# A decoder step with attention, convolution and experts: the convolution on VectorE cut by single tiles, the sample rows' convolution moved from GpSimd to VectorE

## Chip, core and metric

The kernel runs on one core of a Trainium2 chip. What is measured is the time of one execution on the device, in microseconds (us). The core has five engines that run side by side, each through its own list of instructions in order: TensorE (PE; its weight loads are listed as PEld), VectorE (DVE), ScalarE (ACT), GpSimd (POOL) and SyncE (SP), which here only starts transfers. They wait for one another by semaphores.

## The reference

One step of a hybrid decoder layer, in float32, for 1024 prompt tokens and 32 sample tokens (8 sequences with 4 tokens each, with 1024 past positions in a paged cache). The width is 1024. What matters here is the convolution:

```python
    glu = ca * jax.nn.sigmoid(cg)
    return q, k, heads(v), glu
...
def conv_module(glu_ext, w, b, ln_g, ln_b):
    y = lax.conv_general_dilated(glu_ext, w[:, None, :].astype(glu_ext.dtype), (1,), 'VALID',
                                 dimension_numbers=('NWC', 'WIO', 'NWC'),
                                 feature_group_count=CONV_CH) + b
    return jax.nn.silu(layernorm(y, ln_g, ln_b))
...
        q, k, v, glu = mix_project(hp, w_in[l], q_norm[l], k_norm[l])
        att = sb_prompt(q, k, v, sb_bias[l])
        glu_ext = jnp.pad(glu, ((0, 0), (CONV_WIDTH - 1, 0), (0, 0)))
        cv = conv_module(glu_ext, conv_w[l], conv_b[l], conv_ln_g[l], conv_ln_b[l])
        xp = xp + g1p * mix_merge(att, cv, w_out[l])
...
        glu_ext = jnp.concatenate([state_conv[l], glu], axis=1)
        cv = conv_module(glu_ext, conv_w[l], conv_b[l], conv_ln_g[l], conv_ln_b[l])
```

It is a causal depthwise convolution of width 31 over 512 channels, then a layer norm over the channels and a swish. Beside it stands stick-breaking attention with 8 heads (sigmoids and cumulative products in place of a softmax), and behind both an output projection, a router and 16 experts.

## The kernel before

**Stages.** First the modulation vectors; then the projection, tile by tile (8 tiles of 128 prompt tokens, then the 32 sample tokens); then attention in 16 cycles of two units each (a unit is a pair of heads and one block of 128 queries); then the merge of attention and convolution, the router, and the experts.

**The projection.** For each tile TensorE multiplies by five chunks of 512 columns (L1648). VectorE's work per tile is a fixed row: the gate product `glu_t` (L2274), the row sums of the squares (L2281, which wait for ScalarE's L1194), a small L2285 whose root GpSimd takes (L915), and the scaling of queries and keys (L2299); after that GpSimd multiplies by the norm weights (L923), and SyncE stores the tile. Between these stand three groups of convolution taps, `conv_part(t, 0)` to `conv_part(t, 2)`: after the gate product, before the scaling, and after it. The gated values, turned so that channels lie on partitions, are kept in `glu_x` (part of the tile `low`); the output is `cvT`, four groups of 128 channels. A tap is one multiply-and-add per channel group (L2253), over **two** tiles, 256 columns. `conv_taps(pair, chs, t0, t1)` does it for two channel groups of a pair; so tiles 0 to 5 are all done in iterations 2 to 7 and just behind them.

**Attention.** Tiles 6 and 7 are convolved in attention: `conv_tap(tap)` does one tap of these 256 columns for the four channel groups (L2410 for tap 0, L2413), and `TAPS_BY` says how many taps are done by the end of each cycle: one each in cycles 0 to 3, two each in cycles 4 to 13, one each in 14 and 15, 26 in all. The last five follow after attention. In each cycle VectorE does three pairs of scans (L2362) and products (L2372), ScalarE the sigmoids (L1237, L1250) and the copies out of the banks (L1260, L1270), TensorE the scores (L1683), the turning of the results and of cached keys (L1711, L1733), and the values (L1723). Odd cycles also have VectorE's work on the sample rows (L2378 to L2388), which TensorE turns in L1757 before it multiplies by the cached values in L1766.

**GpSimd** waits for the last sample values (`glu_s`) and then convolves the sample rows: 31 taps, each over 4 channel groups x 8 sequences x 4 tokens = 128 columns, as a product (L936) and an addition (L938), into `cvT`'s last 32 columns. Then it sums `cvT` over the four channel groups for columns 0 to 511 and for the sample columns (`ln_sum(0)`, `ln_sum(2)`, L945 to L949). TensorE wants these sums at the end of cycle 14 (`ln_mean`), from which VectorE subtracts the mean (L2419); in cycle 15 VectorE sums the squares (L2425), and the copy L2401 lets TensorE's L1875 go.

**The tile `mods`** holds rows of modulation (`mrow`) and of bias until the last is stored to memory by SyncE (L649); `rows_stored` counts these stores.

## Time and profile before

| what | us |
|---|---|
| time, median of 3 runs | 1175.46 (1175.14 to 1179.53) |
| the profiled execution, its own time | 1175.17 |
| its span, first to last instruction | 1173.4 |
| TensorE busy | 1124.7 |
| VectorE busy | 641.4 |
| ScalarE busy | 355.6 |
| GpSimd busy | 254.6 |

All rows come from one profiled execution. A row of a timeline gives the start from the span's beginning, the time covered by the instructions merged in it, the line, the tiles written and read, the count, and in brackets how long the engine sat idle just before and what released it. Instructions of an engine overlap a little: the time from one start to the next is shorter than one's duration. A busy share tells how full an engine is, not whether anyone waits for it.

### The profile page before, as it was taken

To read this page: it belongs to the slowest core of one execution; us is meant where nothing else is said; L and a number is where in the kernel's file an instruction comes from. 1 tells how busy PE (TensorE), PEld (TensorE's weight loads), DVE (VectorE), ACT (ScalarE), POOL (GpSimd) and SP (SyncE) were. 2 spreads that over 40 slices of the span, in tenths; PEclk is the share of its full clock that TensorE was granted. 3 is DMA by queue.
4 is the path that set the end of the run, shared out by engine and by line. 5 is a ranking of instruction groups with operands and counts; after the bars stand their busy time and mean duration, and the time that the engine had idled before them with its cause. 6 is when DMAs were issued, how large, how long until landed. Compare 5 with 4: busy or idle time off the path is not lost.

```text
span 1173.4 us, 19641 instructions
## 1 busy us (share of the span) xinstructions
PE 1124.7 (96%) x6700; PEld 542.7 (46%) x6700; DVE 641.4 (55%) x1271; ACT 355.6 (30%) x738; POOL 254.6 (22%) x305
## 2 busy tenths in 40 slices
PE   6899999999997989999999999999999999999996
PEld 4444444444445666666544444533333333333333
DVE  0010777877889999998985573832223223223222
ACT  2132221222128879898312222110110110110110
POOL 2011202220229910000010010123323323322322
PEclk9999999999999999999999999999999999999998
DMA  9942332133337565555523356699967697877983
GB/s 369 353 138 108 127 125 99 55 99 108 112 90 277 172 205 184 200 183 177 200 90 108 108 173 230 231 373 335 325 218 285 220 347 266 321 244 265 311 311 114
DMA packets 122630, 242.14 MB, mean 206 GB/s; under 512 B 17406, under 2 KB 31870, under 8 KB 121528
## 3 DMA queue, kind: packets, MB, share of 16 engines
q1 hardware_dynamic: 101729, 206.85, 50.2%
q0 software_dynamic: 16848, 29.66, 7.3%
q10 hardware_dynamic: 3984, 4.72, 1.2%
q8 instruction: 42, 0.69, 0.2%
q14 instruction: 27, 0.22, 0.1%
HBM read 371.46 MB, written 38.17 MB: 349 GB/s over the span
## 4 chain that ended last, share of the span: by engine, by line
PE 73%; DVE 9%; issue 5%; DMA 5%; ACT 5%; POOL 1%; SPq 1%; POOLq 0%; DVEq 0%; ACTq 0%
PE bank L2066 19%; PE bank L1648 19%; PE bank L2079 10%; PE bank L1847 7%; PE bank L1628 2%; PE bank L1711 2%; ACT mid L1270 1%; DVE cvT L2253 1%; PE bank L1683 1%; PE bank L2056 1%; DMA mid<-in_w_ada_dram 1%; DMA h_d<-low 1%; ACT big L1237 1%; PE bank L1766 1%; PE bank L1508 1%
## 5 line engine op out<-in xcount | busy, mean ns | idle before, releaser
L2066 PE MATMUL bank<-big,mid 128*64 128x512 f32 x1104 | 247.3, 594 | 0.0
L1648 PE MATMUL bank<-big 128*128 128x512 f32 x560 | 244.5, 594 | 0.1
L1648 PEld LDWEIGHTS bank<-big 128*128 128x128 f32 x560 | 104.8, 190 | 128.1 <-issue 128.1
L2253 DVE SCALAR_TENSOR_TENSOR cvT<-low,cw,cvT 128x256 f32<-128x256 f32 x360 | 156.4, 509 | 0.0
L2066 PEld LDWEIGHTS bank<-big,mid 128*64 128x64 f32 x1104 | 79.4, 137 | 151.3 <-issue 151.3
L2079 PE MATMUL bank<-big,mid 128*64 128x512 f32 x544 | 119.6, 592 | 0.0
L2362 DVE TENSOR_TENSOR_SCAN big<-big 128x513 f32<-128x513 f32 (+4 forms) x96 | 92.5, 1003 | 1.0 <-ACT big L1237 0.3
L1457 ACT ACTIVATE mid<-bank 128x512 f32<-128x512 f32 x17 | 10.2, 597 | 267.7 <-PE bank L2072 267.7
L915 POOL TENSOR_TENSOR st<-st,mhalf 128x16 f32<-128x16 f32 (+1 forms) x9 | 25.2, 2802 | 245.3 <-DVE st L2285 236.2
L2079 PEld LDWEIGHTS bank<-big,mid 128*64 128x64 f32 x544 | 39.1, 137 | 77.7 <-issue 77.7
L2968 DVE TENSOR_TENSOR mid<-bank,low 128x512 f32<-128x512 f32 x34 | 21.9, 685 | 95.9 <-PE bank L2079 95.9
L1031 POOL DMA_INDIRECT out_dram<-low,o_col x18 | 19.9, 1107 | 193.5 <-DVE low L2972 184.6
L1847 PE MATMUL bank<-mid,big 128*128 128x512 f32 x128 | 58.1, 596 | 0.0
L1847 PE MATMUL bank<-mid,cvT 128*128 128x512 f32 x128 | 58.1, 601 | 0.0
L1711 PE MATMUL bank<-identf,big 128*128 128x128 f32 x288 | 44.5, 283 | 9.8 <-ACT mid L1270 5.1
L1237 ACT ACTIVATE big<-bank,nbb 128x512 f32<-128x512 f32 (+3 forms) x96 | 51.1, 594 | 6.6 <-PE bank L1683 3.6
L2372 DVE TENSOR_TENSOR big<-big 128x512 f32<-128x512 f32 (+3 forms) x96 | 52.4, 583 | 0.2
L1250 ACT ACTIVATE big<-bank,bb 128x512 f32<-128x512 f32 (+3 forms) x96 | 52.1, 618 | 0.0
L2413 DVE SCALAR_TENSOR_TENSOR cvT<-low,cw,cvT 128x256 f32<-128x256 f32 x120 | 50.3, 485 | 0.0
L2905 DVE COPY mid<-bank 128x512 f32<-128x512 f32 x19 | 13.1, 691 | 67.8 <-PE bank L2056 64.0
L1120 ACT ACTIVATE big<-bank,low 128x128 f32<-128x128 f32 x64 | 23.3, 464 | 86.1 <-PE bank L1547 56.1
L1683 PE MATMUL bank<-big 64*128 64x512 f32 (+3 forms) x192 | 44.0, 535 | 2.1 <-ACT big L1250 1.6
(461 smaller groups left out, 1432.8 us busy)
## 6 DMA issues: line engine op xcount, KB each, us to landing
big<-in_w_gate_dram SPq DMA_DIRECT2D x74, 1024.0 KB
big<-in_w_up_dram SPq DMA_DIRECT2D x72, 1024.0 KB
big<-in_w_down_dram SPq DMA_DIRECT2D x72, 1024.0 KB
low<-in_w_ada_dram SPq DMA_DIRECT2D x32, 512.0 KB, 6.2
low<-in_cache_v_dram SPq DMA_DIRECT2D x64, 256.0 KB
big<-in_w_in_dram SPq DMA_DIRECT2D x8, 1280.0 KB, 17.3
mid<-in_w_ada_dram SPq DMA_DIRECT2D x8, 1024.0 KB, 13.5
xt<-in_x_prompt_dram SPq DMA_DIRECT2D x16, 512.0 KB, 5.9
```

Of the source, the lines that this page charges most:

```text
L1237: nc.scalar.activation(keep[w][h][:, first:first + n], bank[:, 2 * (i % 2) + h, 0:n], ACT.Sigmoid, scale=-(HD ** -0.5), bias=nbb[:, 2 * pa ...
L1250: nc.scalar.activation(sig[w][h][:, b0 * P:b1 * P], bank[:, 2 * (i % 2) + h, 0:n], ACT.Sigmoid, scale=HD ** -0.5, bias=bb[:, 2 * pair + h: ...
L1648: mm = pe.matmul(bank[:, 4 if cc == 2 else cc, :], hT[:, s, k, :], w_in_sb[:, k, cc * 512:(cc + 1) * 512], start=(k == 0), stop=(k == KD - 1))
L1683: mm = pe.matmul(bank[:, 2 * (i % 2) + h, 0:n], stage[64 * h:64 * h + 64, s, 0, qb * P:(qb + 1) * P], stage[64 * h:64 * h + 64, s, 1, b0 * ...
L1711: mm = pe.transpose(bank[:, TURN_BANK["a", 2 * i + h], (kb - b0) * P:(kb - b0 + 1) * P], sig[u % 2][h][:, kb * P:(kb + 1) * P], identf[:, :])
L1847: mm = pe.matmul(bank[:, 2 * (t % 2) + cc, :], cat[:, k % NPAIR, t * P:(t + 1) * P], w_out_sb[:, k, cc * 512:(cc + 1) * 512], start=(k == ...
L2066: mm = pe.matmul(bank[half, 2 * s + w, :], xgT[:, s, k, half], held[x][:, k, :], start=(k == 0), stop=(k == KD - 1))
L2079: mm = pe.matmul(bank[half, 6 + w, :], actT[:, s, k, half], wd_sb[:, x, k, w * 512:(w + 1) * 512], start=(k == 0), stop=(k == KF - 1))
L2253: c.put(V.scalar_tensor_tensor(out, src, cw[:, ch, tap:tap + 1], out, ALU.mult, ALU.add))
L2362: V.tensor_tensor_scan(kept, kept, kept, 1.0, ALU.mult, ALU.bypass).then_inc(S["scan_done"], 1)
L2372: V.tensor_tensor(sig[w][h][:, b0 * P:b1 * P], sig[w][h][:, b0 * P:b1 * P], keep[w][h][:, first + b0 * P:first + b1 * P], ALU.mult).then_i ...
L2413: c.put(V.scalar_tensor_tensor(out, x, cw[:, ch, tap:tap + 1], out, ALU.mult, ALU.add))
```

## The change

The change has four pieces, three of them on VectorE.

1. In the projection `conv_taps(first, tiles, t0, t1)` works on one tile or two, always for all four channel groups, and a table `CONV_PARTS` names what each of the three groups of taps in an iteration does. Tiles 0 and 1 are still done as a pair. Tiles 2 to 5 begin one tile at a time (128 columns, 12 or 17 taps), and end as pairs. Tile 6 gets taps 0 to 13 here, alone.
2. In attention `conv_tap` does taps 0 to 13 for tile 7 alone (128 columns), and taps 14 to 30 for both tiles. The table of cycles becomes 0, 2, 2, 2, 2, 2, 4, 7, 9, 12, 14, 16, 18, 20, 22, 24, 26: two taps in cycle 0, none in 1 to 4, then two or three, and two each in cycles 14 and 15.
3. The convolution of the sample rows leaves GpSimd. VectorE does it in four lots, one per token of the four, in cycles 1 to 4: a product of 4 x 8 x 31 = 992 elements into `mods` and a sum over the 31 taps; the last lot adds the bias and raises `smp_conv`. The first lot waits for the stores of the rows that lay in `mods`.
4. GpSimd waits for `smp_conv` before its sums over the channels.

```diff
-            c.put(pool.tensor_tensor(y_smp, glu_s[:, :, :, 0:DS], per_channel(0), ALU.mult))
-            for tap in range(1, CW):
-                c.put(pool.tensor_tensor(t_smp, glu_s[:, :, :, tap:tap + DS], per_channel(tap), ALU.mult))
-                c.wait()
-                c.put(pool.tensor_tensor(y_smp, y_smp, t_smp, ALU.add))
-                c.wait()
-            c.put(pool.tensor_tensor(y_smp, y_smp, per_channel(CW), ALU.add))
...
-            c.wait()
+            pool.wait_ge(S["smp_conv"], 1)
             ln_sum(0)
...
-            def conv_taps(pair, chs, t0, t1):
-
-                n0 = pair * 2 * P
+            def conv_taps(first, tiles, t0, t1):
+
+                n0, n = first * P, tiles * P
                 if t0 == 0:
-                    dve.wait_ge(S["glu_sb"], 2 * pair + 2)
+                    dve.wait_ge(S["glu_sb"], first + tiles)
...
+            CONV_PARTS = {(2, 0): [(0, 2, 0, 6)], (2, 1): [(0, 2, 6, 8)], (2, 2): [(0, 2, 8, 19)],
...
+                          (7, 0): [(4, 2, 25, CW), (6, 1, 0, 7)], (7, 1): [], (7, 2): [(6, 1, 7, 10)]}
+            AHEAD = 14
...
-            conv_taps(NTP // 2 - 2, (2, 3), LATE_TAP, CW)
+            conv_taps(NTP - 2, 1, 10, AHEAD)
...
-                n0 = SEQ - 2 * P
+                n0 = SEQ - P if tap < AHEAD else SEQ - 2 * P
...
+            def conv_sample(n):
+
+                if n == 0:
+                    dve.wait_ge(S["glu_sb"], NT)
+                    for stored in rows_stored:
+                        dve.wait_ge(stored, 8 * NLATE)
+                c.put(V.tensor_tensor(weighed, glu_s[:, :, :, n:n + CW],
+                                      cw[:, :, 0:CW].unsqueeze(2).broadcast_to([P, NCH, DB, CW]), ALU.mult))
+                c.wait()
+                c.put(V.tensor_reduce(y_smp[:, :, :, n], weighed, AX_X, ALU.add))
+                c.wait()
+                if n == DS - 1:
+                    V.tensor_tensor(y_smp, y_smp, cw[:, :, CW:CW + 1].unsqueeze(3).broadcast_to([P, NCH, DB, DS]),
+                                    ALU.add).then_inc(S["smp_conv"], 1)
+
+            TAPS_BY = (0, 2, 2, 2, 2, 2, 4, 7, 9, 12, 14, 16, 18, 20, 22, 24, CW - 5)
...
+                if cy in SMP_AT:
+                    conv_sample(SMP_AT.index(cy))
```

How this moves VectorE's instructions is shown at three places. The names are the program's tiles: `mid` holds gate values, queries and keys, `st` small statistics, `low` the turned gated values, `cw` the tap weights, `big` attention's buffers. The first place is VectorE's list around the end of the projection, from the scaling of tile 6 to the row sums of tile 7, before the change:

```order
L2299 TENSOR_TENSOR mid<-bank,st 128x1024
L2253 SCALAR_TENSOR_TENSOR cvT<-low,cw,cvT 128x256 x22
L2274 TENSOR_TENSOR mid<-bank,mid 128x512
L2250 TENSOR_SCALAR cvT<-low,cw 128x256 x2
L2253 SCALAR_TENSOR_TENSOR cvT<-low,cw,cvT 128x256 x42
L2281 TENSOR_REDUCE st<-mid 128x16
```

The same stretch of VectorE's list after it (one late-row instruction and others outside it are unchanged):

```order
L2289 TENSOR_TENSOR mid<-bank,st 128x1024
L2240 SCALAR_TENSOR_TENSOR cvT<-low,cw,cvT 128x128 x16
L2240 SCALAR_TENSOR_TENSOR cvT<-low,cw,cvT 128x256 x32
L2264 TENSOR_TENSOR mid<-bank,mid 128x512
L2240 SCALAR_TENSOR_TENSOR cvT<-low,cw,cvT 128x256 x24
L2237 TENSOR_SCALAR cvT<-low,cw 128x128 x4
L2240 SCALAR_TENSOR_TENSOR cvT<-low,cw,cvT 128x128 x24
L2271 TENSOR_REDUCE st<-mid 128x16
```

Between the scaling and the gate product 48 instructions stand for 22, between the gate product and the row sums 52 for 44, more than half of them half as wide.

The second place is VectorE's list at the end of cycle 1, before the change:

```order
L2362 SCALAR_TENSOR_TENSOR big<-big 128x256 x2
L2372 TENSOR_TENSOR big<-big 128x256 x2
L2413 SCALAR_TENSOR_TENSOR cvT<-low,cw,cvT 128x256 x4
L2362 SCALAR_TENSOR_TENSOR big<-big 128x256 x2
```

And after it, on VectorE at the same place (the scans are L2352 there, the products L2362):

```order
L2352 SCALAR_TENSOR_TENSOR big<-big 128x256 x2
L2362 TENSOR_TENSOR big<-big 128x256 x2
L2428 TENSOR_TENSOR mods<-low,cw 128x992
L2431 TENSOR_REDUCE cvT<-mods 128x4x8
L2352 SCALAR_TENSOR_TENSOR big<-big 128x256 x2
```

A lot of two wide instructions has taken the place of a tap.

The third place is VectorE's list in cycle 15 and just behind it, before the change:

```order
L2425 TENSOR_REDUCE big<-big 128x512
L2413 SCALAR_TENSOR_TENSOR cvT<-low,cw,cvT 128x256 x4
L2401 COPY big<-bank 64x4x4 x2
L2413 SCALAR_TENSOR_TENSOR cvT<-low,cw,cvT 128x256 x4
L2469 TENSOR_SCALAR st<-bank 128x4
```

And after it, again on VectorE:

```order
L2415 TENSOR_REDUCE big<-big 128x512
L2403 SCALAR_TENSOR_TENSOR cvT<-low,cw,cvT 128x256 x8
L2391 COPY big<-bank 64x4x4 x2
L2403 SCALAR_TENSOR_TENSOR cvT<-low,cw,cvT 128x256 x4
L2480 TENSOR_SCALAR st<-bank 128x4
```

Eight tap instructions stand ahead of the copy in place of four.

## Rows read from the trace of the kernel before

**Rows 1.** The page: busy us (share of the span) xinstructions, by engine.
```profile
PE 1124.7 (96%) x6700; PEld 542.7 (46%) x6700; DVE 641.4 (55%) x1271; ACT 355.6 (30%) x738; POOL 254.6 (22%) x305
```

**Rows 2.** Windows: span; PE, PEld, DVE, ACT, POOL busy (xcount), clock, DMA, GB/s.
```profile
120.00:338.00 218.00, 218.00 (x779) 102.74 (x781) 171.18 (x390) 45.97 (x90) 33.69 (x16) 1.00 0.29 98
...
378.00:404.00 26.00, 24.79 (x290) 16.87 (x289) 25.18 (x42) 22.61 (x54) 23.88 (x28) 1.00 0.50 164
404.00:433.00 29.00, 25.90 (x293) 18.35 (x292) 28.77 (x47) 23.14 (x53) 11.71 (x12) 0.94 0.60 201
433.00:459.00 26.00, 24.79 (x290) 16.86 (x289) 25.75 (x53) 22.50 (x53) 0.00 (x0) 1.00 0.49 164
```

**Rows 3.** Timeline, DVE, projection: start, us, engine, line, tile, count [idle <- releaser].
```profile
259.61 10.89 DVE L2253 SCALAR_TENSOR_TENSOR cvT<-low,cw,cvT 128x256 f32<-128x256 f32 x22
...
292.37 1.22 DVE L2281 TENSOR_REDUCE st<-mid 128x16 f32<-128x1024 f32 x1 [2.81 <-ACT mid L1194]
...
298.20 10.89 DVE L2253 SCALAR_TENSOR_TENSOR cvT<-low,cw,cvT 128x256 f32<-128x256 f32 x22
...
315.86 16.70 DVE L2253 SCALAR_TENSOR_TENSOR cvT<-low,cw,cvT 128x256 f32<-128x256 f32 x42
332.67 1.22 DVE L2281 TENSOR_REDUCE st<-mid 128x16 f32<-128x1024 f32 x1
```

**Rows 4.** Timelines of GpSimd, TensorE and the sync queue, start of attention.
```profile
338.42 2.55 POOL L923 TENSOR_TENSOR mid<-mid,qkw 128x1024 f32<-128x1024 f32 x1 [1.34 <-DVE mid L2299]
...
349.57 1.13 PE L1683 MATMUL bank<-big 64*128 64x512 f32 x4 [0.51 <-DMA big<-out_dram]
...
358.85 0.56 SPq L649 DMA_DIRECT2D g_d<-mods  x1
```

**Rows 5.** Groups by form: line, tiles, shapes, count; busy us, mean ns; idle.
```profile
L2413 DVE SCALAR_TENSOR_TENSOR cvT<-low,cw,cvT 128x256 f32<-128x256 f32 x84 | 34.1, 472 | 0.0
...
L2372 DVE TENSOR_TENSOR big<-big 128x256 f32<-128x256 f32 x12 | 4.3, 397 | 0.0
...
L2372 DVE TENSOR_TENSOR big<-big 128x128 f32<-128x128 f32 x12 | 2.9, 278 | 0.0
...
L2754 DVE SCALAR_TENSOR_TENSOR mid<-mid 128x144 f32<-128x144 f32 x1 | 0.3, 308 | 0.0
```

**Rows 6.** Timeline, PE, attention: L1766's starts and two waits for DVE.
```profile
372.63 0.44 PE L1757 MATMUL bank<-identf,big 128*128 128x128 f32 x2 [2.31 <-DVE big L2388]
...
378.44 1.96 PE L1766 MATMUL bank<-low,big 128*32 128x128 f32 x64
...
404.21 1.96 PE L1766 MATMUL bank<-low,big 128*32 128x128 f32 x64
...
414.66 1.64 PE L1711 MATMUL bank<-identf,big 128*128 128x128 f32 x8 [2.01 <-DVE big L2372]
...
433.57 1.96 PE L1766 MATMUL bank<-low,big 128*32 128x128 f32 x64
...
459.35 1.96 PE L1766 MATMUL bank<-low,big 128*32 128x128 f32 x64
```

**Rows 7.** Timelines, attention: scans with and without GpSimd's work; L2388 and L1757.
```profile
351.62 3.05 DVE L2362 TENSOR_TENSOR_SCAN big<-big 128x512 f32<-128x512 f32 x2
...
408.54 4.46 DVE L2362 TENSOR_TENSOR_SCAN big<-big 128x512 f32<-128x512 f32 x2
...
461.67 2.32 DVE L2362 TENSOR_TENSOR_SCAN big<-big 128x512 f32<-128x512 f32 x2
...
477.28 0.49 DVE L2388 SCALAR_TENSOR_TENSOR big<-big 128x260 f32<-128x260 f32 x1
...
478.38 0.39 PE L1757 MATMUL bank<-identf,big 128*128 128x128 f32 x2
```

**Rows 8.** Timelines of DVE and PE, last two cycles.
```profile
551.68 2.29 DVE L2419 TENSOR_TENSOR cvT<-cvT,bank 128x2048 f32<-128x2048 f32 x1 [3.02 <-PE bank L1782]
...
569.78 1.02 PE L1875 MATMUL bank<-mean_of,big 128*128 128x1 f32 x8 [0.27 <-DVE big L2401]
```

More of the change, by code:

```diff
@@ L2238, in _ @@
             var_x(1)
-            def conv_taps(pair, chs, t0, t1):
-                n0 = pair * 2 * P
+            def conv_taps(first, tiles, t0, t1):
+                n0, n = first * P, tiles * P
                 if t0 == 0:
-                    dve.wait_ge(S["glu_sb"], 2 * pair + 2)
+                    dve.wait_ge(S["glu_sb"], first + tiles)
                 for tap in range(t0, t1):
-                    for ch in chs:
-                        out = cvT[:, ch, n0:n0 + 2 * P]
-                        src = glu_x[:, ch, n0 + tap:n0 + tap + 2 * P]
+                    for ch in range(NCH):
+                        out = cvT[:, ch, n0:n0 + n]
+                        src = glu_x[:, ch, n0 + tap:n0 + tap + n]
                         if tap == 0:
```

28 lines of the change are left out of this document (13 added, 15 removed).

## The prediction

> **What bounds the kernel now.** I read the page first: TensorE is busy 96% of the span, VectorE 55% [rows 1]. Such a share is an average over stages, so the table of windows comes next [rows 2]. In the projection (120 to 338 us) TensorE never rests and VectorE is busy 171 of 218 us: it has room there. In attention (352 to about 565 us) VectorE is busy nearly all the time, and TensorE nearly as much: 25.75 and 24.79 of 26 us in the window from 433. Two engines are full together, so the table can't say which of them sets the pace. That is read from a marker that returns every second cycle, the start of the sample values' product, L1766 [rows 6]: 378.44, 404.21, 433.57, 459.35. The steps are 25.77, 29.36 and 25.78 us. From 378 to 404 VectorE did one tap per cycle and GpSimd was busy 23.9 of 26 us; from 433 to 459 it did two taps per cycle and GpSimd nothing. **The step is the same to 0.01 us under two quite different loads of VectorE**, and TensorE shows the same 290 instructions and 24.79 busy us in both windows [rows 2]. So there TensorE with its round trips over ScalarE sets the pace, and 25.8 is its floor. VectorE decides only where TensorE waits for it by name: at 372.63 (2.31 us) and at 414.66 (2.01 us) [rows 6]. After 570 TensorE leads again.
>
> **Part 1, the price of a half-wide tap.** A tap of 256 columns starts 0.396 us after the one before: 42 in 16.70 us, less one duration of 0.47, over 41 [rows 3, 5]. No tap of 128 columns is in the trace. The nearest rows are the products of L2372: 397 ns at 256 columns, 278 at 128, so half the width takes off 119 ns; one column per cycle would take off 133 (the scans and L2372 at larger widths are near that). That makes 0.396 - 0.119 = 0.277 to 0.263 us. From above I bound it at 0.308, the duration of an operation of the same kind with 144 columns [rows 5], from below at 0.26. I take **0.27**. The Trainium skill (VectorE: DVE Perf Modes, section "The TRN2 errata") speaks against such splitting: each instruction that reads SBUF pays a fixed extra, measured there as about 150 cycles, and tiles of 512 elements or more are advised. By its figure a half tap would cost (128 + 150)/0.96 = 290 ns, an estimate from that page, and the start of attention below would come about 5 us late in place of 2.5; the 278 ns of L2372 as a duration is near it, but its starts lie closer together than its duration, so the trace is on the cheaper side.
>
> **Part 2, the projection.** Full taps fall from 372 to 256 instructions, and 288 half ones come: 256 x 0.396 + 288 x 0.27 = 179 us in place of 147. Most of these 32 us go into idle time of VectorE, if they lie where it is idle. Per tile there are two stretches that can hold taps: from the gate product (L2274) to the row sums (L2281), which wait for ScalarE's squares, and from the scaling (L2299) to the next gate product. GpSimd's product L923 runs in the second and takes time from VectorE: 22 taps took 10.89 us where 22 x 0.396 + 0.07 = 8.79 are due, so 2.1 us are lost each time [rows 3]. With that the second stretch overruns in tiles 2 to 6 and the next gate product comes 3 to 5.5 us late, which nobody notices, as TensorE wants it only in its next tile, some 15 us or more later; the first stretch is shortened to match. Counted through, tiles 3, 4 and 5 end the first stretch 1.2, 2.3 and 1.4 us before the squares. From tile 5 in numbers: the second stretch starts at 259.61, 68 half taps take 18.4, plus 2.1: 280.1. Gate product 0.6, late rows 0.35, 40 half taps 10.8: 291.85, still ahead of 292.37 where the row sums began [rows 3]. Second stretch of tile 6: 298.20 + 16 x 0.27 + 32 x 0.396 + 2.1 = 317.3. Tile 7: 317.9 + 24 x 0.396 + 28 x 0.27 = 335.0 in place of 332.67. Here no slack is left, since VectorE already was the last to arrive there. So the row sums of tile 7 are **2.4 us late**, and behind them hang the root on GpSimd, L2299, L923 (338.42), the three loads on the sync queue and the first scores of attention at 349.57, which waited for that load [rows 4]. The small rows behind (12 and 16 half taps in place of 8 and 10 full ones) add 0.1 us. **Term: +2.5 us.** At 0.26 per half tap it is +1.8; at 0.30 tile 6 too is late for its squares, and it is +7.
>
> **Part 3, GpSimd's sample convolution goes.** Its 62 instructions (352 to 408 us) take VectorE's time as L923 does. In cycle 0 this makes up most of VectorE's lateness: its first two scans took 3.05 us where the same two take 2.32 at 461.67 [rows 7]. That ratio over the 21 us from 351.6 to L2388's end at 372.6 gives 5 us; I take 4. TensorE can use no more than its wait of 2.31 us at 372.63. **Term: -2.3.** From 378 to 404 nothing is gained, as shown. Then the step to 433.57 is 3.6 to 4.0 us above the floor (25.77 or 25.35, which alternate): at 408.54 two scans took 4.46 us where the same two take 2.32 at 461.67 [rows 7], TensorE waited 2.01, and its granted clock is 0.94 over that window of 29 us [rows 2], which is some 3.5 us at 1.2 in place of 2.4 GHz, right behind that wait. Much of this is the channel sum on GpSimd (L945 to L949, 408.4 to 416.5), not the convolution. It is not removed but moved: it now waits for the fourth lot and runs at the end of cycle 4, some 9 us later. **Term for the gone wait and dip: -4.0.** What it costs in its new place: it will lie on the scans of cycle 5 and the chain that ends in L2388. In cycle 9, the same cycle of a later pair, VectorE ends that chain at 477.77 and TensorE takes it up at 478.38 [rows 7]: 0.6 us to spare. Against it stands the loss of 4.46 - 2.32 = 2.1 us. **Term: +1.5**; 0 if VectorE is ahead by then (it has 0.8 us less to do in each of cycles 1 to 4 than the later cycles), 3.9 if the clock dips again.
>
> **Part 4, VectorE in attention.** Taken out: 56 full taps become half ones, 56 x 0.126 = 7.1 us. Put in: four lots, each a product of 992 elements and a sum of the same (a sum of 1024 takes 1.22 us [rows 3]), so 4 x 2.45 + 0.3 = 10 us. Per cycle it has 2.4 us of this work in cycles 1 to 4, then 2.1 to 3.2: never above the 3.2 that cycles 5 to 13 hid before. Worth nothing at the floor, and costing nothing. Its new wait in cycle 1, for the stored rows, holds back the scans behind it; that store is issued at 358.85 [rows 4] and VectorE arrives at 375 or later, 16 us behind it; the loads before the first scores needed about 6 [rows 4], so it is free.
>
> **Part 5, the last cycle.** The tap table now leaves two taps for cycle 15 where one stood. They lie between the sum L2425 and the copy L2401, for which TensorE waited 0.27 us at 569.78 [rows 8]. Four more full taps: 4 x 0.396 = 1.6, all of it seen. **Term: +1.6.** The tap added in cycle 14 lies ahead of a wait of 3.02 us for the mean [rows 8] and is hidden.
>
> **Sum.** 2.5 - 2.3 - 4.0 + 1.5 + 1.6 = -0.7 us. The profiled execution took 1175.17 us (span 1173.4, so 1.8 around it), 0.3 below the median of 1175.46. Forecast: **1174.5 us**. The rest of the kernel is only moved in time.
>
> **Rivals.** (a) *VectorE does set attention*, as its 97 to 99% suggest. Then all its work counts: -7.1 for the taps, +10 for the lots, and the gone disturbance of 6 to 10 us, about -5; the terms of parts 3 and 5 fall away, +2.5 stays: 1172.5, and 1169 if all ends are good. For it: TensorE's waits at 372 and 414. Against it: equal steps of 25.77 and 25.78. (b) *Slower: the half taps cost 0.31 us or more.* The place is tiles 6 and 7. At 0.31 the same count gives row sums 1.1 us late in tile 4, 3.9 in tile 6 and 8.5 in tile 7; with -3.2 from the rest that is 1180.5, at 0.33 it is 13.8 late and 1186. Against it: that L2372's and the scans' widths all scale by about one cycle per column. (c) *The channel sum is fully hidden in its new place*: 1173.0. (d) *The dip of the clock comes back*, in cycle 5 or at 570 where TensorE now rests 1.9 us: 2 to 4 us more, 1177 to 1179.
>
> **Chances.** Forecast with its own bounds (1172.5 to 1177) 0.50, (a) 0.12, (b) 0.12, (c) 0.12, (d) 0.14. The range that holds 8 in 10: 1170.0 to 1181.5. Half a per cent, 5.9 us, is about what a measurement of this kernel can tell from no change. Below 1169.6: half of (a)'s best end, 0.06. Above 1181.3: most of (b), 0.10. Between: 0.84.
>
> **What would show it.** Half taps: duration near 345 ns and starts 0.27 us apart. Row sums of tile 7 near 335, first scores near 352. L1766 first near 378.6, then steps of 25.8, 26.9 to 27.3 (with the moved sum), 25.8. Lots of 2.4 us. A wait of TensorE of about 1.9 us before L1875's product. The forecast is wrong if the steps fall below 25.3 us (then VectorE was the bound), or if tile 6's row sums are late (then the half tap costs more).

## The result, and the profile after

The changed kernel takes **1179.45 us** in the median (1177.61 to 1181.44, 8 runs), the one before 1175.3 beside it (1173.34 to 1179.53, 8 runs): a ratio of 1.0033, 95% interval 1.002 to 1.0047. It is slower by a third of a per cent; the forecast was 1174.5. The profiled execution after took 1177.95 us with a span of 1176.2, the one before 1175.17 and 1173.4, so the two traces differ by 2.8 us and the medians by 4.15.

The page of the kernel after, busy time by engine and the clock row of the 40 slices:

```profile
PE 1126.7 (96%) x6700; PEld 543.2 (46%) x6700; DVE 661.9 (56%) x1452; ACT 356.2 (30%) x738; POOL 201.3 (17%) x243
...
PEclk9999999999998999999999999999999999999998
```

GpSimd has lost 53 us and VectorE gained 20 [rows 1], as meant. Apart from the last, one slice of the clock shows an 8, the thirteenth, from 353 to 382 us: attention's first cycles.

The timeline of VectorE after, in the projection and behind it (line numbers are 10 to 13 lower than before; L2240 is the tap, L2271 the row sums, L2352 the scans):

```profile
262.23 16.88 DVE L2240 SCALAR_TENSOR_TENSOR cvT<-low,cw,cvT 128x128 f32<-128x128 f32 x64
...
280.99 9.53 DVE L2240 SCALAR_TENSOR_TENSOR cvT<-low,cw,cvT 128x128 f32<-128x128 f32 x36
291.90 1.22 DVE L2271 TENSOR_REDUCE st<-mid 128x16 f32<-128x1024 f32 x1 [1.38 <-ACT mid L1181]
...
334.18 1.22 DVE L2271 TENSOR_REDUCE st<-mid 128x16 f32<-128x1024 f32 x1
...
370.40 1.81 DVE L2352 TENSOR_TENSOR_SCAN big<-big 128x384 f32<-128x384 f32 x2 [3.91 <-ACT big L1224]
```

Half taps start 0.262 us apart (16.88 less one duration of 0.36, over 63). The row sums of tile 6 (291.90) still wait 1.38 us for ScalarE, so nothing is late there. Those of tile 7 come at 334.18 where they came at 332.67 [rows 3]; since this execution began 0.47 us earlier (the gate product of tile 2 starts at 119.17, before at 119.64), they are 1.98 us late.

GpSimd and the sync queue after, at the start of attention:

```profile
339.93 2.41 POOL L923 TENSOR_TENSOR mid<-mid,qkw 128x1024 f32<-128x1024 f32 x1 [1.34 <-DVE mid L2289]
342.37 0.36 SPq L608 DMA_DIRECT2D out_dram<-mid  x1
342.78 1.58 SPq L610 DMA_DIRECT2D out_dram<-mid  x1
...
345.92 0.43 SPq L631 DMA_DIRECT2D big<-out_dram  x1
```

The same issue (L610) took 0.43 us before, at 341.40. This holds the loads behind it back by another 1.15 us. It is no single case: in all seven traces of this study with the half taps and the late row sums, one of the three stores in a row takes 1.13 to 1.58 us to issue; in the eight others, which have the old taps or ten taps ahead, none takes more than 0.79. Two of these eight are late by 2.6 us and show 0.79 and 0.43, so lateness alone is not the reason, which stays open.

The timeline of TensorE after (L1670 scores, L1720 and L1698 turns, L1733 the sample rows' scores, L1753 the sample values' product that serves as marker, L1744 the turned sample rows, L1862 and L1834 the tail):

```profile
352.27 1.13 PE L1670 MATMUL bank<-big 64*128 64x512 f32 x4 [3.68 <-DMA big<-out_dram]
...
358.08 1.94 PE L1720 MATMUL bank<-identf,big 128*128 128x128 f32 x8 [0.46 <-ACT qTs L1152]
...
361.72 1.92 PE L1698 MATMUL bank<-identf,big 128*128 128x128 f32 x8
...
369.19 1.93 PE L1733 MATMUL bank<-mid,xt 128*32 128x256 f32 x32
...
381.92 1.95 PE L1753 MATMUL bank<-low,big 128*32 128x128 f32 x64
...
393.38 1.12 PE L1698 MATMUL bank<-identf,big 128*128 128x128 f32 x8 [0.34 <-ACT mid L1257]
...
407.68 1.95 PE L1753 MATMUL bank<-low,big 128*32 128x128 f32 x64
...
428.35 0.44 PE L1744 MATMUL bank<-identf,big 128*128 128x128 f32 x2 [1.48 <-DVE big L2378]
...
434.16 1.96 PE L1753 MATMUL bank<-low,big 128*32 128x128 f32 x64
...
459.93 1.95 PE L1753 MATMUL bank<-low,big 128*32 128x128 f32 x64
...
571.93 1.02 PE L1862 MATMUL bank<-mean_of,big 128*128 128x1 f32 x8 [1.83 <-DVE big L2391]
```

The windows of TensorE after, start of attention (span; PE busy, count; granted clock; DMA share; GB/s):

```profile
350.00:352.00 2.00, 0.00 (x0) 1.00 1.11 335
352.00:354.00 2.00, 1.73 (x8) 0.86 0.49 144
354.00:356.00 2.00, 1.67 (x4) 0.50 0.84 290
356.00:358.00 2.00, 1.55 (x8) 0.50 0.92 285
358.00:360.00 2.00, 1.92 (x10) 0.50 0.99 346
360.00:362.00 2.00, 2.00 (x9) 0.50 0.50 170
362.00:364.00 2.00, 2.00 (x12) 0.58 0.29 66
364.00:366.00 2.00, 1.65 (x13) 1.00 0.96 324
```

The rest of TensorE ahead of the first scores has grown from 0.51 us [rows 4] to 3.68, and behind it stand about 10 us in which the granted clock is 0.50, which is 1.2 in place of 2.4 GHz. Eight turns take 1.92 us there and 1.12 at 393.38. VectorE, which had been the late one in this cycle, now waits 3.91 us at 370.40 for sigmoids, which ScalarE does only behind its copies of what was turned there. Further on all is near the forecast: the steps of the marker are 25.76, 26.48 and 25.77 us in place of 25.77, 29.36 and 25.78 [rows 6] (26.9 to 27.3 was the forecast for the second), with a wait of 1.48 us in the second, and the wait at the tail is 1.83 in place of 0.27 [rows 8].

**Cycle 0 in two parts.** One more row of the kernel before, its scores of the sample rows:

```profile
363.87 1.93 PE L1746 MATMUL bank<-mid,xt 128*32 128x256 f32 x32
```

From the first scores to this product took 14.30 us before (363.87 less 349.57) and 16.92 after (369.19 less 352.27); from there to the marker 14.57 before, with the wait of 2.31 in it [rows 6], and 12.73 after, with no wait for VectorE. So cycle 0 gained 1.8 us by the wait that is gone and lost 2.6 in the stretch at the low clock.

**Stages.** So that executions can be laid side by side, the span is cut at five events of the trace, and the differences of their start times are listed for all kernels of this study, which the next section tells of one by one. *Start*: from tile 2's gate product to the first scores. *Cycle 0*: to the first marker. *Cycles*: to the eighth marker. *Tail*: to the product that waits for VectorE's copy (L1862). *Behind*: to the next product of this kind. What lies ahead of these stages took 118.9 to 122.2 us and what lies behind them 558.2 to 562.3, in all 15 traces, with no code changed there and no order by kernel; two single traces can therefore differ by some us for no reason, and the stages say more than the spans.

| kernel | median us | start | cycle 0 | cycles | tail | behind |
|---|---|---|---|---|---|---|
| before | 1175.3 to 1175.7 | 229.93 | 28.87 | 182.85 | 8.49 | 44.05 |
| after | 1179.45 | 233.10 | 29.65 | 179.96 | 10.05 | 44.05 |
| a_fill | 1179.28 | 232.63 | 27.83 | 180.08 | 10.06 | 45.74 |
| a_fill2 | 1178.41 | 232.89 | 30.27 | 180.08 | 10.05 | 44.05 |
| a_tail1 | 1176.32 | 232.64 | 30.44 | 179.97 | 8.48 | 44.05 |
| a_fill_tail1 | 1174.28 | 232.37 | 26.95 | 180.61 | 8.47 | 44.06 |
| a_sum_early | 1177.62 | 233.14 | 28.09 | 178.98 | 10.06 | 45.75 |
| a_ahead10 | 1174.35 | 229.36 | 28.30 | 180.44 | 10.05 | 45.74 |
| a_ahead10_tail1 | 1171.24 | 229.35 | 27.93 | 180.46 | 8.48 | 44.05 |
| a_ahead10_best | 1170.07 | 229.35 | 28.50 | 178.84 | 8.46 | 44.04 |
| b_late | 1178.51 | 232.99 | 30.04 | 182.09 | 8.46 | 44.05 |
| b_late_fill | 1180.26 | 232.59 | 30.25 | 182.84 | 8.46 | 44.04 |
| b_tail2 | 1177.68 | 230.12 | 30.25 | 181.86 | 10.05 | 44.04 |
| s_split | 1181.05 | 232.55 | 31.66 | 178.98 | 10.06 | 45.75 |
| l_lots | 1177.02 | 229.85 | 27.27 | 186.81 | 8.47 | 44.04 |

Names with a begin at the kernel after, those with b at the one before. Before against after: +3.17, +0.78, -2.89, +1.56 and 0.00, together +2.62 of the 2.8 us.

### The profile page after: what moved, and what is told of

Same layout as the page of the kernel before. It is cut to its first block, busy times and chain, and to the rows that moved or that the text cites. A ratio compares the mean times of both kernels' runs of the same rounds, so it can differ in the third digit from the quotient of the medians.

```text
span 1176.2 us, 19764 instructions
## 1 busy us (share of the span) xinstructions
PE 1126.7 (96%) x6700; PEld 543.2 (46%) x6700; DVE 661.9 (56%) x1452; ACT 356.2 (30%) x738; POOL 201.3 (17%) x243
## 4 chain that ended last, share of the span: by engine, by line
PE 72%; DVE 10%; ACT 5%; issue 5%; DMA 5%; SPq 1%; POOL 1%; ACTq 0%; POOLq 0%; DVEq 0%
PE bank L2053 19%; PE bank L1635 17%; PE bank L2066 10%; PE bank L1834 7%; DVE cvT L2240 3%; PE bank L1698 2%; PE bank L1615 2%; PE bank L1670 2%; ACT mid L1257 1%; ACT big L1224 1%; PE bank L2043 1%; PE bank L1720 1%; DMA h_d<-low 1%; DMA mid<-in_w_ada_dram 1%; PE bank L1710 1%
## 5 line engine op out<-in xcount | busy, mean ns | idle before, releaser
L2240 DVE SCALAR_TENSOR_TENSOR cvT<-low,cw,cvT 128x128 f32<-128x128 f32 (+1 forms) x520 | 182.1, 425 | 0.0
L2352 DVE TENSOR_TENSOR_SCAN big<-big 128x513 f32<-128x513 f32 (+4 forms) x96 | 87.4, 951 | 10.3 <-ACT big L1224 9.8
L1444 ACT ACTIVATE mid<-bank 128x512 f32<-128x512 f32 x17 | 10.2, 598 | 268.3 <-PE bank L2059 268.3
L1834 PE MATMUL bank<-mid,big 128*128 128x512 f32 x128 | 58.1, 597 | 0.0
L1834 PE MATMUL bank<-mid,cvT 128*128 128x512 f32 x128 | 58.1, 601 | 0.0
L1698 PE MATMUL bank<-identf,big 128*128 128x128 f32 x288 | 45.0, 285 | 7.9 <-ACT mid L1257 5.1
L1670 PE MATMUL bank<-big 64*128 64x512 f32 (+3 forms) x192 | 46.0, 557 | 4.1 <-DMA big<-out_dram 3.7
L2362 DVE TENSOR_TENSOR big<-big 128x512 f32<-128x512 f32 (+3 forms) x96 | 49.3, 552 | 0.2
L2961 DVE TENSOR_TENSOR xt<-xt,bank 128x512 f32<-128x512 f32 x18 | 12.4, 687 | 61.3 <-ACT xt L1427 49.4
```

What stands on the lines that cost most here:

```text
L1670: mm = pe.matmul(bank[:, 2 * (i % 2) + h, 0:n], stage[64 * h:64 * h + 64, s, 0, qb * P:(qb + 1) * P], stage[64 * h:64 * h + 64, s, 1, b0 * ...
L1698: mm = pe.transpose(bank[:, TURN_BANK["a", 2 * i + h], (kb - b0) * P:(kb - b0 + 1) * P], sig[u % 2][h][:, kb * P:(kb + 1) * P], identf[:, :])
L1834: mm = pe.matmul(bank[:, 2 * (t % 2) + cc, :], cat[:, k % NPAIR, t * P:(t + 1) * P], w_out_sb[:, k, cc * 512:(cc + 1) * 512], start=(k == ...
L2240: c.put(V.scalar_tensor_tensor(out, src, cw[:, ch, tap:tap + 1], out, ALU.mult, ALU.add))
L2352: V.tensor_tensor_scan(kept, kept, kept, 1.0, ALU.mult, ALU.bypass).then_inc(S["scan_done"], 1)
L2362: V.tensor_tensor(sig[w][h][:, b0 * P:b1 * P], sig[w][h][:, b0 * P:b1 * P], keep[w][h][:, first + b0 * P:first + b1 * P], ALU.mult).then_i ...
```

## The experiments

The theory after the result, **C**: the late row sums open a rest of TensorE ahead of the first scores, the clock falls behind it, and so the wait that the change removes from cycle 0 is paid again there. The rival **L**: only the lateness counts, or VectorE's load in attention, and the clock is a bystander.

**Fillers in the rest (a_fill).** The kernel after, and TensorE turns a constant 24 times into a bank that the first scores overwrite.

```diff
             pe.wait_ge(S["qk_sq"], NTP)
+            for _ in range(24):
+                pe.transpose(bank[:, 0, 0:P], identf[:, :], identf[:, :])
             scores(0)
```

> The changed kernel with 24 turns of the identity (128 columns each, about 0.13 us apart, 3.1 us in all) put on TensorE between its last work of the projection and the first scores of attention, where it rested 3.68 us and the granted clock then stood at half (1.2 in place of 2.4 GHz) from about 353.7 to 363.6 us. Theory C (the clock dip is what my sum left out): the clock stays at 2.4 GHz, the first scores still start near 352.3, the first marker (start of the sample values' product in cycle 1) comes 26.6 us behind them in place of 29.65, at 378.8 to 379.5, and the time falls by 2.5 to 3.1 us, to 1176.5. Rival D (the first cycle is long for another reason: transfers that land late, ScalarE or page loads): marker stays at 381.9 and the time at 1179.5.

Measured: 1179.28 us (5 runs), ratio to before 1.0033, interval 1.002 to 1.0046: no gain in the time, where C wanted 1176.5. In the trace cycle 0 is 1.8 us shorter (27.83; the clock shows one short dip only), and the tail has something new. Windows of TensorE and its timeline in this kernel:

```profile
572.00:576.00 4.00, 4.00 (x7) 0.58 0.37 119
```

```profile
569.73 1.02 PE L1864 MATMUL bank<-mean_of,big 128*128 128x1 f32 x8 [1.83 <-DVE big L2393]
570.61 5.38 PE L1836 MATMUL bank<-mid,big 128*128 128x512 f32 x8
```

Behind the wait of 1.83 us the clock falls here too, and eight products take 5.38 us; the same eight took 3.68 in the kernel after, at full clock. The difference of 1.70 us is the whole difference in the column *behind* (45.74 against 44.05). What cycle 0 gained in this trace the tail gave back.

**The late start alone (b_late).** The kernel before, with eight small products on VectorE ahead of tile 7's row sums.

```diff
+                if t == NTP - 1:
+                    for _ in range(8):
+                        c.wait()
+                        c.put(V.tensor_tensor(row_no[:, :], identf[:, :], identf[:, :], ALU.mult))
                 dve.wait_ge(S["qk_sq"], t + 1)
```

> The kernel before, with eight dependent products of 128 columns on VectorE (about 0.33 us each, 2.6 us) ahead of the row sums of tile 7, and nothing else changed. It measures the price of lateness by itself. Theory C: first scores 2.6 us later (352.2), a rest of TensorE of about 3.2 us before them and half the clock behind it for about 10 us; the dip costs 2 to 3 us on top in cycle 0, less what VectorE's wait there (2.31 us) hides of it; total 3 to 5 us slower, about 1179. Rival D: just the 2.6 us, 1177.9.

Measured: 1178.51 us (7 runs), ratio 1.0027 (1.0016 to 1.0038). TensorE's first scores, and the windows behind them:

```profile
355.23 1.39 PE L1683 MATMUL bank<-big 64*128 64x512 f32 x4 [3.56 <-DMA big<-out_dram]
```

```profile
356.00:360.00 4.00, 3.60 (x12) 0.50 0.79 224
360.00:364.00 4.00, 3.54 (x16) 0.50 0.89 309
```

A delay of 2.6 us of one engine, put into the kernel before, brings the same rest, the same dip and most of the loss: the start is 3.06 us later, cycle 0 1.2 longer. The time itself, 3.1 us above the kernel before, lies between the two numbers expected (1179 with a price for the dip, 1177.9 without) and doesn't decide between them. In the trace the first part of cycle 0 takes 16.97 us, 2.7 more than before, and TensorE's wait for VectorE behind it has shrunk from 2.31 to 0.81: this kernel hides 1.5 us of the dip.

**The half taps and the tap table alone (s_split).** The kernel after, with the sample rows' convolution on GpSimd as before and no lots on VectorE.

```diff
+            c.put(pool.tensor_tensor(y_smp, glu_s[:, :, :, 0:DS], per_channel(0), ALU.mult))
+            for tap in range(1, CW):
...
-            pool.wait_ge(S["smp_conv"], 1)
+            c.wait()
             ln_sum(0)
...
-                if cy in SMP_AT:
-                    conv_sample(SMP_AT.index(cy))
```

> The other half of the change alone: the convolution by single tiles in the projection, 14 taps of tile 6 there, the new tables of taps, but the sample convolution on GpSimd as before. Row sums of tile 7 near 334.2 to 335, first scores near 352, clock dip behind them. VectorE is disturbed by GpSimd again in cycles 0 to 3. Theory: start +2.7, cycle 0 a little longer by the dip but TensorE then waits less for VectorE's L2388 chain (one of the two hides the other, +0 to +1), the step to 433 between floor and 29.4 (VectorE has no taps in cycles 1 to 4, so it is ahead: wait and dip there gone, -3 to -4), tail +1.6. Total +0.5 to +2.5, 1176.8. If the split itself were the loss, 1179 or more.

Measured: 1181.05 us (6 runs), ratio 1.0047 (1.0035 to 1.0059), the slowest of all; the forecast of 1176.8 was missed by 4.3 us. Cycle 0 is 31.66 us: the clock is low behind the late start, and with GpSimd at work beside it VectorE lets TensorE wait 2.44 us at 378.79, behind which the clock falls again. But the *cycles* take 178.98, and TensorE waits nowhere for VectorE between 404 and 440: the wait and the dip of before in cycle 4 are gone **although GpSimd does all its old work**. The lighter tap table is enough for that, without the move of the convolution; the move alone, with the old table and without the lots, was not run. The tail of this trace has the dip as well:

```profile
575.18 1.02 PE L1876 MATMUL bank<-mean_of,big 128*128 128x1 f32 x8 [1.84 <-DVE big L2405]
576.07 5.38 PE L1848 MATMUL bank<-mid,big 128*128 128x512 f32 x8
```

**The lots alone (l_lots).** The kernel before, with its taps and tap table, and the four lots on VectorE.

```diff
-            c.put(pool.tensor_tensor(y_smp, y_smp, per_channel(CW), ALU.add))
...
-            c.wait()
+            pool.wait_ge(S["smp_conv"], 1)
             ln_sum(0)
...
+                if cy in SMP_AT:
+                    conv_sample(SMP_AT.index(cy))
```

> The kernel before with only the sample convolution moved (four lots on VectorE in cycles 1 to 4, GpSimd waits for them); the projection and the taps stay as before, full width, one per cycle in cycles 0 to 3. First scores stay at 349.6 with no dip. Theory of the floor (VectorE only counts where TensorE waits for it): first marker at 376.1 (the 2.31 us wait gone), step to the second 25.8 to 26.8 (VectorE has 4.0 us of extra work per cycle there, 0.8 more than later cycles hide), step to the third 27 to 28.5 (5.6 us of work in cycle 4 and the channel sum in cycle 5), then the floor; no term at the tail. Total 2.5 to 5 us faster than before, 1171.5. Rival A (VectorE sets the pace): lots cost 10, the disturbance gives back 6 to 10, so 1175 to 1179.

Measured: 1177.02 us (12 runs), ratio 1.0017 (1.0006 to 1.0029), where the theory of the floor wanted 1171.5; the number lies in the range of the other one, that VectorE sets the pace. Cycle 0 is 27.27 us, 1.6 less than before: so much the removal gives there where the start is on time. Then comes a row that nobody had foreseen, on TensorE in cycle 5:

```profile
428.28 0.69 PE L1743 MATMUL bank<-identf,big 128*128 128x128 f32 x2 [6.17 <-DVE big L2374]
...
436.12 1.96 PE L1752 MATMUL bank<-low,big 128*32 128x128 f32 x64
```

Full taps and lots together are too much for VectorE in cycles 1 to 5: the lateness adds up and is collected at one place, with the clock at 0.61 from 428 to 434. The slack that the expectation counted on is not there. The other marker steps are still at the floor (25.80 and 25.79 us to either side of this one), so VectorE's load counts through this one wait. The two pieces of the change need each other: the table pays for the lots.

**One tap in the last cycle (a_tail1), and with fillers (a_fill_tail1).**

```diff
-            TAPS_BY = (0, 2, 2, 2, 2, 2, 4, 7, 9, 12, 14, 16, 18, 20, 22, 24, CW - 5)
+            TAPS_BY = (0, 2, 2, 2, 2, 2, 4, 7, 9, 12, 14, 16, 18, 20, 23, 25, CW - 5)
```

> The changed kernel with one tap in cycle 15, as before the change, and three in cycle 14 in place of two. If the only price in the last cycle is four more taps ahead of the copy that TensorE waits for: that wait falls from 1.83 to about 0.3 us and the time by 1.6 us, to about 1177.8. If the rest of 1.8 us also brings a clock dip in the fused product behind it in some executions (seen in the kernel with fillers, 1.7 us), up to 3.3 us, about 1176.5. If the tail has no part in the loss: 1179.4.

> The changed kernel with both: 24 small products on TensorE ahead of the first scores, and one tap in cycle 15. If the clock dip in cycle 0 and the one at the tail stand for the missing time: first sample values' product 2.3 us earlier, no dip behind the copy, 2.3 + 1.6 + up to 1.7 less than the changed kernel, 1174 to 1175.5. If the fillers only move time (as their run alone, 1179.3, could be read): about 1177.8, as with one tap in cycle 15 alone.

The tap that leaves cycle 15 goes to cycle 13 by this edit (20 to 23), not to cycle 14 as was expected. Measured: a_tail1 1176.32 us (12 runs), ratio 1.0003 (0.9989 to 1.0017), 3.1 less than after. With fillers 1174.28 (12 runs), ratio 0.9979 (0.9968 to 0.9989), 2.0 less than a_tail1 and 5.0 less than a_fill. The tail stage is back at 8.48. The start of attention with fillers, TensorE:

```profile
348.80 2.78 PE L1775 MATMUL bank<-identf 128*128 128x128 f32 x24
351.90 1.13 PE L1670 MATMUL bank<-big 64*128 64x512 f32 x4 [0.32 <-DMA big<-out_dram]
...
378.85 1.95 PE L1753 MATMUL bank<-low,big 128*32 128x128 f32 x64
```

The granted clock is 1.00 from 350 to 380, and cycle 0 takes 26.95 us: the forecast had 26.6 (378.6 less 352). With it down cycle 0 is 29.65 or, in a_tail1, 30.44.

**Row sums on time (a_ahead10).** Ten taps of tile 6 ahead of attention in place of fourteen, so that 16 half taps leave the list in front of tile 7's row sums.

```diff
-                          (7, 0): [(4, 2, 25, CW), (6, 1, 0, 7)], (7, 1): [], (7, 2): [(6, 1, 7, 10)]}
-            AHEAD = 14
+                          (7, 0): [(4, 2, 25, CW), (6, 1, 0, 3)], (7, 1): [], (7, 2): [(6, 1, 3, 6)]}
+            AHEAD = 10
...
-            conv_taps(NTP - 2, 1, 10, AHEAD)
+            conv_taps(NTP - 2, 1, 6, AHEAD)
```

> The changed kernel with ten taps of tile 6 done ahead of attention in place of fourteen: 16 half taps fewer in front of tile 7's row sums, 16 full taps in place of half ones in attention. If the loss is the late start with the clock dip that follows it: row sums 2 to 4 us earlier, TensorE's rest ahead of the first scores about 0.5 us, no granted clock below 0.9 in cycle 0, first sample values' product 3.5 to 4.5 us earlier, time 1175 to 1176. If only the lateness itself counts: 2.3 us earlier, 1177. If VectorE's load in attention decides: the 2.1 us of added work show in cycles 5 to 7, about 1179.5 or more.

Measured: 1174.35 us (12 runs), ratio 0.9991 (0.9978 to 1.0004), 5.1 less than after. The start is 3.7 us shorter, cycle 0 1.35. The 2.1 us of taps that moved into attention hardly show: *cycles* is 180.44 against 179.96. Nor is every dip tied to a late start: here TensorE doesn't rest ahead of the first scores at all, and still its clock falls for 3.4 us from 354.02, behind a wait of 1.40 us for ScalarE that all traces without the long rest have.

**All together (a_ahead10_tail1, a_ahead10_best).** The last kernel with one tap in cycle 15; and in "best" GpSimd's sum over columns 0 to 511, which doesn't need the sample rows, also goes ahead of the wait.

```diff
-            pool.wait_ge(S["smp_conv"], 1)
             ln_sum(0)
+            pool.wait_ge(S["smp_conv"], 1)
             ln_sum(2)
```

> The changed kernel with ten taps of tile 6 ahead of attention and one tap in cycle 15; GpSimd's channel sum stays behind the fourth lot. If the four terms add up (ten taps alone: 1174.35; with all: 1170.07): 1174.35 less 1.6 to 3.3 for the tail is 1171.0 to 1172.8, with a wait of 1.5 us in cycle 5. If the early channel sum and not the tail made most of the last step: near 1174.

> The last one with one tap in cycle 15 as well, and with GpSimd's sum over columns 0 to 511 ahead of its wait for the sample rows. If all four named terms are right (late start and its dip 4 us, wait in cycle 5 1.5 us, wait at the tail 1.6 us, dip behind it up to 1.7): 1170.5 to 1172.5, below both kernels. If the sum for the channels costs its old wait and dip in cycle 4 again: 4 us more, 1174.5 to 1176.5.

Measured: 1171.24 us (6 runs), ratio 0.9955 (0.9939 to 0.9971), and **1170.07 us** (6 runs), ratio 0.9953 (0.9938 to 0.9967). Both beat the kernel before by half a per cent; that the last edit adds anything in this kernel is not shown (0.9953 against 0.9955). Page and timeline of "best":

```profile
PE 1120.7 (96%) x6700; PEld 540.0 (46%) x6700; DVE 661.0 (57%) x1436; ACT 355.8 (30%) x738; POOL 201.8 (17%) x243
```

```profile
330.42 1.22 DVE L2271 TENSOR_REDUCE st<-mid 128x16 f32<-128x1024 f32 x1 [0.62 <-ACT mid L1181]
...
348.46 1.13 PE L1670 MATMUL bank<-big 64*128 64x512 f32 x4
...
428.08 1.96 PE L1753 MATMUL bank<-low,big 128*32 128x128 f32 x64
...
564.26 1.02 PE L1862 MATMUL bank<-mean_of,big 128*128 128x1 f32 x8 [0.24 <-DVE big L2391]
```

The row sums wait for ScalarE again, the first scores for nothing, and the copy for 0.24 us. TensorE is busy 6.0 us less than in the kernel after with the same 6700 instructions; the 10.2 us at half the clock in cycle 0, which are gone, account for up to 5.1 of them. But cycle 0 is 28.50 us in this trace, against 27.93 in a_ahead10_tail1, which has all but the early sum: VectorE makes TensorE wait 1.12 us at 371.14.

**The early channel sum alone (a_sum_early).** The kernel after with that last edit only.

> The changed kernel with GpSimd's sum over columns 0 to 511 ahead of its wait for the sample rows, so that it runs in cycle 0 and not in cycle 4 to 5. If the wait of 1.48 us in cycle 5 comes from that sum alone: that wait gone, its step 25.3, time 1.5 us less, about 1177.9. If the sum costs as much in cycle 0, where VectorE's scans lie beside it: first sample values' product 1 to 2 us later and 1179.5.

Measured: 1177.62 us (12 runs), ratio 1.0022 (1.001 to 1.0034), 1.8 less than after; the two intervals overlap, so the time alone doesn't show the gain. In the trace the wait in cycle 5 is gone and its step is 25.36 us in place of 26.48: 1.1 us, which is the whole gain in *cycles* (178.98). Cycle 0 is 28.09, 1.6 less than after, for another reason: TensorE rests 3.71 us ahead of the first scores, as in the kernel after, but the clock is low for 3.4 us only, from 352.26, where it was low for 10.2.

**Lateness without the rest (b_late_fill).** b_late, with the 24 fillers.

> The kernel before, with tile 7's row sums held back by 2.6 us and 24 small products on TensorE in the rest that this makes ahead of the first scores. The delay alone gave 1178.51, its first sample values' product 30.0 us after the first scores against 28.9. If the clock dip is a price of its own beside the lateness: granted clock 1.0 ahead of the scores, first sample values' product about 2 us nearer to them, 1176 to 1177. If only the lateness counts: 1178.5 as without the fillers.

Measured: 1180.26 us (8 runs), ratio 1.0039 (1.0025 to 1.0053): no gain. The rest is filled, the clock is up at the start, and the first part of cycle 0 takes 14.31 us in place of 16.97. But cycle 0 is 30.25 us all the same, because another wait has taken over on TensorE:

```profile
374.78 0.44 PE L1757 MATMUL bank<-identf,big 128*128 128x128 f32 x2 [2.13 <-DVE big L2394]
```

In the kernel before GpSimd slows VectorE in this cycle, and TensorE waits for VectorE in any case; a dip at the start shortens that wait, to 0.81 us in b_late. That is one half of the 2.9 us which the second part has lost against b_late. The other is that the clock falls behind this wait too, for 3.4 us from 375.36. b_tail2, the kernel before up to this point, has the same in its trace:

```profile
363.88 1.93 PE L1746 MATMUL bank<-mid,xt 128*32 128x256 f32 x32
...
372.46 0.44 PE L1757 MATMUL bank<-identf,big 128*128 128x128 f32 x2 [2.14 <-DVE big L2388]
```

```profile
374.00:376.00 2.00, 2.00 (x10) 0.50 1.08 362
```

Its second part takes 15.94 us, in the kernel before 14.57 with no dip behind the wait of 2.31. So C was wrong in the time of this kernel: half of the first dip is covered there, and where it is taken away a second one can follow. In the kernel after the cover is gone, since that is what the change removed.

**The tail taken apart (a_fill2, b_tail2).** a_fill with 15 more fillers in the rest at the tail, where the copy stays late; and the kernel before with one tap moved from cycle 14 to cycle 15.

```diff
             def ln_var(j):
+                if j == 0:
+                    for _ in range(15):
+                        pe.transpose(bank[:, 1, 0:P], identf[:, :], identf[:, :])
```

```diff
             TAPS_BY = [max(cy, min(2 * cy - 4, CYCLES + cy - 6)) for cy in range(CYCLES + 1)]
+            TAPS_BY[CYCLES - 1] -= 1
```

> The changed kernel with 24 small products on TensorE ahead of the first scores, as in the run that gave 1179.28, and 15 more in its rest at the tail, ahead of the product that waits for VectorE's copy; two taps stay in cycle 15. If a clock dip behind that rest has a price of its own: the wait for VectorE shrinks to about 0.2 us in the row with the copy as late as ever, granted clock 1.0 from 568 to 584, and the time is 1.7 us or more below 1179.3, at most 1177.6. If the 1.8 us of lateness are all there is: 1179.3 again, and only one tap in cycle 15 helps.

> The kernel before with one tap moved from cycle 14 to cycle 15, the tail of the change by itself. By the sum of the prediction: TensorE's wait for the copy 1.8 us in place of 0.27 and 1.6 us more, 1176.9. If a clock dip follows that rest: up to 3.3 us more, 1178.6. If the tail is covered by something else in the kernel before: 1175.3.

Measured: a_fill2 1178.41 us (12 runs), ratio 1.0019 (1.0009 to 1.003), 0.9 less than a_fill, not the 1.7; b_tail2 1177.68 (12 runs), ratio 1.002 (1.0011 to 1.0029), so 2.0 us for the moved tap, between the two numbers expected. TensorE at the tail, a_fill2:

```profile
574.14 1.02 PE L1867 MATMUL bank<-mean_of,big 128*128 128x1 f32 x8 [0.19 <-DVE big L2396]
575.03 3.68 PE L1836 MATMUL bank<-mid,big 128*128 128x512 f32 x8
```

The same in b_tail2:

```profile
571.73 1.02 PE L1875 MATMUL bank<-mean_of,big 128*128 128x1 f32 x8 [1.82 <-DVE big L2401]
572.62 3.68 PE L1847 MATMUL bank<-mid,big 128*128 128x512 f32 x8
```

So the dip behind this rest comes in some executions only: in four of the six traces in which the rest stands unfilled (a_fill, s_split, a_sum_early, a_ahead10; not in after and b_tail2), and in none of the nine others, where the wait is about 0.25 us or filled. At 1.70 us each that makes 1.1 on average, and with the wait of 1.57 the tail costs 2.7. Three pairs of medians that differ by this tap alone say 3.1, 3.1 and 2.0 us; a_fill against a_fill_tail1 says 5.0, which is more than the traces explain.

Cycle 0 of a_fill2 shows what else happens there. It takes 30.27 us in spite of the fillers, all of it lost in the second part (the first took 14.31), with this row of TensorE and this window behind it:

```profile
377.55 0.66 PE L1720 MATMUL bank<-identf,big 128*128 128x128 f32 x4 [1.30 <-DMA big<-in_cache_k_dram]
```

```profile
378.00:380.00 2.00, 2.00 (x11) 0.54 1.08 363
```

A load of cached keys came late, and the clock fell behind that.

**The price of a dip.** The first part of cycle 0, from the first scores to the sample rows' scores, was measured in all 15 traces; beside it stands how long the granted clock was 0.50 within it.

| low clock, us | first part of cycle 0, us | traces |
|---|---|---|
| 0 | 14.29 to 14.32 | before, a_fill2, a_fill_tail1, a_ahead10_tail1, b_late_fill, b_tail2, l_lots |
| 0 | 15.12 | a_ahead10_best |
| 3.4 | 15.32 to 15.44 | a_fill, a_sum_early, a_ahead10 |
| 6.8 | 15.42 | s_split |
| 10.2 | 16.92, 16.97 | after, b_late |
| 12.3 | 17.94 | a_tail1 |

With the clock up this part is the same in the kernel before and in the changed one, save for the one trace with the early channel sum. A low stretch of 3.4 us costs 1.0 to 1.1 us there, the one of 6.8 us no more, those of 10.2 us 2.6 and the one of 12.3 us 3.6.

## Why the prediction was wrong, point by point

**The price of a half tap** (0.27 us taken, 0.277 to 0.263 worked out): 0.262 measured. Rival (b), which needed 0.31, is out. The Trainium skill (VectorE: DVE Perf Modes, section "The TRN2 errata") would have made it 290 ns, an estimate from its figure of about 150 cycles; the trace has the start distance 28 ns under that, and here the measurement decides.

**The projection** (+2.5): the stretches came out as counted, tiles 3 to 6 still waiting for ScalarE, tile 7's row sums 1.98 us late where 2.4 was forecast (335.0 less 332.67 is 2.3). The term missed the sync queue, 1.15 us more, and came to +3.17.

**Cycle 0** (-2.3): **this is the step that failed.** It measured +0.78, 3.1 us off, which is nearly all of the miss in the traces (-0.7 forecast for the sum, +2.8 measured). The working priced the late start at its length, 2.5 us, and put the clock behind it at nothing. But the late start makes TensorE rest for 3.7 us with nothing else to do, the clock falls to 0.50 behind it, and the first part of cycle 0 took 2.6 us more (16.92 for 14.30). The removed wait was a gain as forecast, but a smaller one: the second part took 1.8 us less, not 2.3; the lots alone (l_lots) saved 1.6, and the three changed kernels with the clock up through all of cycle 0 are 1.9, 0.9 and 0.4 us under the kernel before (26.95, 27.93 and 28.50 us). The two terms also touch: the wait that was removed would have hidden some 1.5 us of the dip, as in b_late. Rival (d) had the mechanism, with 2 to 4 us and 1177 to 1179, but looked for it in cycle 5 and at 570, where it does come in some executions, and not at the first scores, the one rest whose growth the prediction itself had worked out.

**The wait and dip of cycle 4** (-4.0, with +1.5 for the moved channel sum): the stage measured -2.89 against -2.5, and s_split -3.87 for the first part alone. The size was near and the reason was not shown: the prediction laid it to GpSimd's channel sum, and in s_split GpSimd keeps all its work and the wait is gone, so the lighter load of VectorE in cycles 1 to 4 is enough. About 1.1 us of it is luck of one execution: b_tail2, with the same code there, has this step at 28.25 us and no dip in it, for 29.36 in the trace before. The moved sum cost 1.1 us in place of 1.5, by the steps of a_sum_early (25.36 against 26.48).

**VectorE in attention** (0): right for the whole change, and right by the floor of 25.35 to 25.8 us per marker step, which no kernel of the study fell below; rival (a), VectorE as the bound of every cycle, is out. But the reason given, that the work per cycle stays under what other cycles hid, holds only because the half taps and the new table make room in cycles 1 to 4: with full taps, l_lots ran into a wait of 6.17 us.

**The last cycle** (+1.6): the wait is 1.83 us, the stage +1.56. Behind it comes the dip of rival (d) in part of the executions; the one profiled had none. This is the likely reason that the medians differ by 4.15 us and the traces by 2.8; it wasn't shown execution by execution.

**What stays open.** That the late row sums are the root is shown by a_ahead10 (5.1 us less, twice, with and without the tap at the tail), of which 3.7 are lateness and the remainder is cycle 0. What the dip is worth in the median time is not: fillers at the start gained 2.0 us in one pair of medians and 0.2 in the other, and the kernel before with late row sums was 1.8 slower with them, where the intervals overlap. In the traces each dip has its price, but others come in other places, behind waits of 1.3 to 2.4 us, in one execution and not in the next. Why a rest of 3.71 us brought 3.4 us at the low clock in a_sum_early and one of 3.68 brought 10.2 is open, and so are the slow issue on the sync queue and the late load of cached keys in a_fill2.

## What to carry to other kernels

Before a late start is priced, look at what TensorE does meanwhile: a rest that grows from 0.5 to 3.7 us in front of a stage costs its length and then, in the traces here, a stretch of 3 to 14 us at half the clock. Ask also what a removed wait had been hiding. Where an engine with room takes over work, place it behind the last result that someone waits for: the same change with four taps fewer ahead of attention, one tap fewer in the last cycle and one wait moved by a line is 0.5% faster than the kernel before instead of 0.3% slower. And test the parts of a bundle alone; here one part paid for the other, and one gain came without the cause that had been argued for it.

## What the runs showed of the hardware

TensorE's granted clock fell to 0.50 (1.2 GHz, for 2.4) at each of the five rests of 3.1 to 3.7 us ahead of the first scores, for 3.4 us (a_sum_early) to 13.7 us (a_tail1, where it fell before the rest had ended), and in part of the executions behind shorter ones: 1.83 us at the tail (four of six), 2.13 and 2.14 us for VectorE in cycle 0 (b_late_fill, b_tail2) but not 2.31 in the kernel before, 1.30 us after 0.77 in a_fill2. The Trainium skill (TensorE: Matmul & The Clock Gate, section "HAM oscillation — how this bites in real kernels") tells of a kernel whose work starts cold again after each wait for a transfer; the windows of the kernel after agree, 0.50 from 354 to 362 behind a wait for a load. The same code shows a dip in one execution and not in the next (b_tail2 and the kernel before in cycle 0), and at the tail it costs 1.70 us each time (5.38 against 3.68 us for eight products).

Half as wide an operation on VectorE costs well over half: 0.262 us from start to start for 128 columns, 0.396 for 256.
